# A two-layer streaming encoder on eight cores: the first chunks on two DMA queues, four biases by ScalarE, and three small reorderings

## The chip, the cores and the metric

One Trainium2 chip, all eight cores, one launch. The time is that of the slowest core, in device microseconds (us). Cores come in pairs (0 and 1, 2 and 3, ...) whose loads show in each other's rates.

## The reference

256 tokens of width 1024 go through two layers. Layer 0 mixes tokens by a gMLP, layer 1 by sliding-window attention with four chunks of 64 tokens; each is followed by PEER, which picks 16 experts for each of 8 heads by product keys and sums them.

```python
h = rmsnorm(x, norm_mix_g[0])
z = gelu(h @ w_in + b_in); u, v = split(z)          # 1024 -> 2 x 3072
sv = W_s @ layernorm(v) + b_s                       # per 128-token block, 8 groups, chunk-causal
x = x + (u * sv) @ w_out + b_out
x = x + peer_ffn(rmsnorm(x, norm_ffn_g[0]))         # u_table, v_table: 16384 experts x 1024
x = x + swa_mixer(rmsnorm(x, norm_mix_g[1]))        # q, k, v, T5 bias, sinks, softmax, w_o
x = x + peer_ffn(rmsnorm(x, norm_ffn_g[1]))
return rmsnorm(x, norm_out_g)
```

peer_ffn: q = h @ w_query; scores against 2 x 128 sub-keys for each head; top 16 of each half; top 16 of the 256 sums; softmax; out = sum of gelu(h . u[e]) * gate * v[e].

## The kernel before

Four even cores do the work, one 64-token chunk each. Core c handles its own chunk and the one ahead of it, 128 rows in all (the "window"), and a third chunk's v values alone (the "ext" part, needed by the spatial gating). The odd core of each pair (the "twin") runs the same program on zeros: its expert indices and its row numbers `pair_at` are shifted past the table's end, so that its indirect DMAs move nothing. Its plain DMAs do move their bytes.

All dense weights are cut into 124 chunks of 128 x 1024 floats (512 KB): 0 to 23 the v columns of w_in, four for each of six v groups; 24 to 47 the u columns; 48 to 71 w_out; 72 to 87 the first queries; 88 to 95 attention's q; 96 to 99 k and v; 100 to 107 w_o; 108 to 123 the second queries. They pass in order through `raw`, 18 buffers. The first `FIRST = 18` are loaded by SP, one plain DMA each (L401); the others come two at a time, as "pairs", by an indirect DMA from GpSimd (`pair(k)`, L452 to L465, rows of 8 KB). A pair waits until both of its buffers' chunks have been used (`pe_done`, or `lo_done` where only the split parts are used later). `PAIRS_EARLY` pairs, up to chunk 87, are issued ahead of the gathers of layer 0 (L493), the rest behind them (L500).

Chunks 0 to 71 are used in split precision: ScalarE copies a chunk into `w_hi` (`split_hi`, L523), VectorE subtracts for `w_lo` (`split_lo`, L751), five buffers each; TensorE makes three products for each half chunk (`three`, L1167). The same is done to the normed input: `hT_hi` on ScalarE (L539), `hT_lo` on VectorE (`evict_hT_lo`, L777 to L781). In the v part TensorE does, for each group, four chunks of `win_products`, then `add_bias` (L1172, a selecting product over 512 columns), then the ext products of the group (`ext_products`, L1197, narrow, on the raw chunk) and their bias (`ext_bias`, L1204); group 0's ext part is done behind group 1's window products, when `hT_ext` is there (VectorE's `turn_ext`, L982). Group g uses PSUM banks 4 + 2 (g mod 2) and the next; from group 2 on TensorE waits for the GELU of group g - 2 (L1419). ScalarE interleaves splits and GELUs by program order (L629 to L637), four chunks ahead.

Expert layers: slot by slot, GpSimd gathers one row of u and v for each token (1 MB a slot, L484), nine buffers `uv`; VectorE takes the dot product with h (L926), ScalarE the GELU, VectorE a diagonal matrix `diag` (L947), TensorE adds diag times v into PSUM (L1341 in layer 0 with 128 slots, L1347 in layer 1 with 64). The last three slots' rows are gathered in halves (`gather_halves`, L438): all three u halves, then all three v halves. In layer 1 ScalarE loads its Exp table (L707) ahead of the copy of the first query (`own_query_out(0)`, L714). `keep_busy` (L1375) makes products of ones that nobody reads, early in the program.

Of the kernel before, what the change touches and what calls it, by code (L numbers as in the profile page):

```python
# [29 lines left out]
P = 128  # L30
# [53 lines left out]
FIRST = RAW  # L84
# [7 lines left out]
WARM = (2, 3)  # L92

EXT_AT = 2
UV = 9
# [70 lines left out]
def build(nc, a, out):  # L166
    with ExitStack() as ctx:
# [105 lines left out]
        g0 = region(9 * KB)  # L273
        gb, = within(g0, g0 + 9 * KB, ("gb", [P, GB, 2, GROUP_DIM], F32))
# [49 lines left out]
        win_done = sem("win_done")  # L324
        first_piece_mm = sem("first_piece_mm")
# [64 lines left out]
        def _(sp):  # L390
            sp.dma_start(x[:], a["x_win"]).then_inc(x_in[0], DONE)
            sp.dma_start(ident[:], a["ident"]).then_inc(ident_in, DONE)
            sp.dma_start(gain_cols[:], a["gain_cols"]).then_inc(gain_cols_in, DONE)
            for n in range(FIRST):
                if n == EXT_AT:
                    sp.dma_start(x_ext[:], a["x_ext"]).then_inc(x_in[1], DONE)
                if n == AHEAD:
                    sp.dma_start(pair_at[:], a["pair_at"]).then_inc(pair_at_in, DONE)
# [11 lines left out]
            sp.dma_start(gain[:], a["ffn0"].partition_broadcast(P)).then_inc(gain_in, DONE)  # L410
            for i, g in enumerate(GROUP_ORDER):
# [25 lines left out]
        def _(pool):  # L437
            def gather_halves(layer):  # L438

                rows = a[f"experts{layer}"].rearrange("e (a d) -> (e a) d", a=2)  # L440
                slots = range(SLOTS[layer] - SPLIT, SLOTS[layer])
                for i, s in enumerate(slots):
# [4 lines left out]
                for i, s in enumerate(slots):  # L447
                    n = SLOT0[layer] + s
                    pool.indirect_dma_start(uv[:, n % UV, D:2 * D], None, rows, bass.IndirectOffsetOnAxis(
                        expert_uv[:, i, 1:2], 0), bounds_check=2 * EXPERTS - 1, oob_is_err=False).then_inc(uv_in[n % UV], DONE)  # L450

            def pair(k):  # L452
# [6 lines left out]
                else:  # L459
# [31 lines left out]

            pool.wait_ge(pair_row_done, 1)
            for k in range(PAIRS_EARLY):  # L493
                pair(k)

# [4 lines left out]
            for k in range(PAIRS_EARLY, PAIRS_IN):  # L500
# [11 lines left out]
        def _(act):  # L512
# [103 lines left out]

            def evict_usT(g):
# [11 lines left out]
            for i in range(PER_GROUP * V_GROUPS):  # L629
# [77 lines left out]
            nc.scalar.preload_act_table(ACT.Exp)  # L707
# [18 lines left out]
            own_query_out(0)  # L726
            act.wait_ge(rstd_done, N_FFN1 + 1)
# [16 lines left out]
        def _(dve):  # L744
# [31 lines left out]

            def evict_hT_lo(half):  # L777
                dve.wait_ge(hT_hi_done, half + 1)
                blocks = slice(half * HALF_BLOCKS, (half + 1) * HALF_BLOCKS)
                nc.vector.tensor_tensor(hT_lo[:, blocks, :], xT[:, blocks, :], hT_hi[:, blocks, :].bitcast(F32),  # L780
                                        ALU.subtract).then_inc(hT_lo_done, 1)  # L781
# [130 lines left out]
            def experts(layer):  # L912
# [3 lines left out]
                for s in range(SLOTS[layer]):  # L916
# [27 lines left out]
                    if s0 + s >= DIAGS:  # L944
# [3 lines left out]
                                            gate[:, s:s + 1], ALU.mult, ALU.mult).then_inc(diag_done, 1)  # L948
            dve.wait_ge(x_in[0], DONE)
# [15 lines left out]
            evict_hT_lo(0)  # L965
            scale_xT(1)
            split_lo(1)
            evict_hT_lo(1)
# [10 lines left out]
            dve.wait_ge(pair_at_in, DONE)  # L979
            nc.vector.tensor_copy(pair_row[:], pair_at[:]).then_inc(pair_row_done, 1)  # L980
# [185 lines left out]
        def _(pe):  # L1166
            def three(to, l_hi, l_lo, r_hi, r_lo, start, stop):  # L1167
                nc.tensor.matmul(to, l_hi, r_hi, start=start, stop=False)  # L1168
                nc.tensor.matmul(to, l_hi, r_lo, start=False, stop=False)  # L1169
                return nc.tensor.matmul(to, l_lo, r_hi, start=False, stop=stop)  # L1170

            def add_bias(to, row, start=False):  # L1172
# [614 lines left out]
```

## Time and profile before

| | |
|---|---|
| three runs | 717.85, 718.56, 731.02 us; median 718.56 |
| the profiled execution | 717.74 us, span of its slowest core (core 6) 716.0 us |
| even cores 0, 2, 4, 6 | spans 712.6, 713.1, 715.0, 716.0 us |
| odd cores 1, 3, 5, 7 | spans 661.4, 658.3, 655.4, 655.1 us |
| busy share of core 6's span | TensorE 82%, VectorE 73%, GpSimd 43%, ScalarE 28% |
| bytes by queue | GpSimd's (q0) 257.18 MB, SP's (q1) 20.07 MB |

All rows further below are from the profiled execution, of core 6 where no other core is named. A row of a timeline gives the start, the duration, the engine, the line, the operation, what it writes and reads, and in brackets the engine's idle time ahead of it with what ended it. Times in a row of several instructions are for all of them. TensorE's ends are modelled.

### The profile page before, as it was taken

The page shows a single profiled execution, that of the slowest core. Times are in us where ns is not written, and L with a number is a line of the kernel's source. Part 1 is how long each engine was busy: PE and PEld are TensorE (multiplying, and loading weights), DVE is VectorE, ACT ScalarE, POOL GpSimd, SP SyncE. Part 2 cuts the span into 40 slices and gives each one's busy share as a digit, 9 for nine tenths or more (in the row PEclk, how much of TensorE's full clock was granted, in tenths as well). Part 3 has the DMA queues.
Part 4 walks back from the last instruction along what each step waited for, and adds up shares of the span by engine and source line. Part 5 has one row for each costly group of instructions (what it writes and reads, how often), then busy time and mean ns, then how long its engine had stood idle before and what let it go on. Part 6 is the DMA issues. An engine that isn't in the chain of part 4 may idle for free.

```text
span 716.0 us, 7082 instructions; the slowest of 8 cores (655.1 to 716.0 us)
## 1 busy us (share of the span) xinstructions
PE 586.6 (82%) x2104; PEld 282.6 (39%) x2104; DVE 524.4 (73%) x1233; ACT 200.8 (28%) x437; POOL 304.9 (43%) x259
## 2 busy tenths in 40 slices
PE   7999999994999999687777878878995776666666
PEld 4677777773555544232222222222553231110111
DVE  6575799977968787786969687666236879787564
ACT  4655687643131303020020202001222030202001
POOL 0122443324544455364544535446224456646340
PEclk9999999997999999999999999999998796857665
DMA  8999899988999999999999999999988999999994
GB/s 252 342 359 403 330 358 332 331 303 286 425 421 420 422 422 419 423 421 421 422 421 421 422 420 422 422 419 418 420 341 309 427 418 423 420 421 422 420 421 193
DMA packets 43749, 277.68 MB, mean 388 GB/s; under 512 B 5760, under 2 KB 6272, under 8 KB 12864
## 3 DMA queue, kind: packets, MB, share of 16 engines
q0 software_dynamic: 36224, 257.18, 88.4%
q1 hardware_dynamic: 7488, 20.07, 8.3%
q8 instruction: 16, 0.26, 0.1%
q14 instruction: 21, 0.17, 0.1%
HBM read 276.97 MB, written 0.26 MB: 387 GB/s over the span
## 4 chain that ended last, share of the span: by engine, by line
DMA 33%; PE 30%; DVE 21%; issue 9%; ACT 3%; POOL 2%; SPq 1%; DVEq 0%; POOLq 0%; ACTq 0%
DMA uv<-experts,expert 27%; PE ps L1341 7%; DVE gain L926 6%; PE ps L1197 3%; PE ps L1168 3%; DMA raw<-pairs,pair_row 3%; PE ps L1170 3%; PE ps L1169 3%; PE ps L1232 2%; PE ps L1347 2%; DVE w_lo L751 2%; DMA uv<-experts,expert_uv 2%; DMA raw<-stream 2%; DVE diag L947 2%; PE ps L1279 2%
## 5 line engine op out<-in xcount | busy, mean ns | idle before, releaser
L484 POOL DMA_INDIRECT uv<-experts,expert x186 | 227.3, 1222 | 239.4 <-PE ps L1341 138.3
L1341 PE MATMUL ps<-uv,diag 128*128 128x512 f32 x512 | 247.2, 613 | 57.7 <-DVE diag L947 55.8
L926 DVE CUSTOM_DVE_ANT_0 gain<-uv,h_sb 128x1024 f32<-128x1024 f32 x192 | 234.5, 1221 | 53.6 <-DMA uv<-experts,expert 53.2
L1341 PEld LDWEIGHTS ps<-uv,diag 128*128 128x128 f32 x512 | 90.0, 190 | 197.3 <-DVE diag L947 129.4
L575 ACT ACTIVATE act_v<-dot 128x1 f32<-128x1 f32 x192 | 38.8, 202 | 358.6 <-DVE dot L926 358.4
L1347 PE MATMUL ps<-uv,diag 128*64 128x512 f32 x256 | 98.0, 865 | 50.0 <-DVE diag L947 48.3
L462 POOL DMA_INDIRECT raw<-pairs,pair_row x53 | 63.2, 1193 | 140.1 <-PE ps L1197 55.6
L751 DVE TENSOR_TENSOR w_lo<-raw,w_hi 128x1024 fp32r<-128x1024 f32 x72 | 85.2, 1218 | 27.2 <-ACT w_hi L523 26.5
L523 ACT ACTIVATE w_hi<-raw 128x1024 fp32r<-128x1024 f32 x72 | 75.4, 1059 | 26.7 <-PE ps L1170 19.2
L947 DVE TENSOR_SCALAR diag<-ident,act_v,gate 128x128 f32<-128x128 f32 x128 | 45.0, 351 | 34.0 <-ACT act_v L575 34.0
L1347 PEld LDWEIGHTS ps<-uv,diag 128*64 128x64 f32 x256 | 16.4, 172 | 126.2 <-DVE diag L947 120.5
L1168 PE MATMUL ps<-w_hi,hT_hi 128*128 128x512 f32 x96 | 39.2, 409 | 3.2 <-DVE hT_lo L780 1.8
L1169 PE MATMUL ps<-w_lo,hT_hi 128*128 128x512 f32 x96 | 37.5, 391 | 0.0
L1170 PE MATMUL ps<-w_hi,hT_lo 128*128 128x512 f32 x96 | 37.5, 391 | 0.0
L947 DVE TENSOR_SCALAR diag<-token_sum,act_v,gate 128x64 f32<-128x64 f32 x64 | 20.5, 320 | 16.7 <-ACT act_v L575 16.7
L1232 PE MATMUL ps<-raw,hT 128*128 128x256 f32 x128 | 32.5, 381 | 0.1
L1232 PEld LDWEIGHTS ps<-raw,hT 128*128 128x128 f32 x128 | 23.3, 190 | 10.3 <-issue 7.7
L1168 PEld LDWEIGHTS ps<-w_hi,hT_hi 128*128 128x128 f32 x96 | 18.0, 187 | 12.7 <-DVE w_lo L751 3.8
L1197 PE MATMUL ps<-raw,hT_ext 128*64 128x256 f32 x192 | 22.0, 382 | 0.2 <-DVE hT_ext L989 0.2
L1170 PEld LDWEIGHTS ps<-w_hi,hT_lo 128*128 128x128 f32 x96 | 18.0, 188 | 4.0
L1168 PE MATMUL ps<-w_hi,usT_hi 128*128 128x512 f32 x48 | 19.4, 405 | 0.0
L1169 PEld LDWEIGHTS ps<-w_lo,hT_hi 128*128 128x128 f32 x96 | 18.0, 188 | 3.3
(225 smaller groups left out, 550.5 us busy)
## 6 DMA issues: line engine op xcount, KB each, us to landing
raw<-stream SPq DMA_DIRECT2D x18, 512.0 KB, 15.0
gb<-ln_gb SPq DMA_DIRECT2D x8, 384.0 KB, 7.4
uv<-experts,expert POOLq DMA_INDIRECT x186, 16.4
keys<-keys SPq DMA_DIRECT2D x2, 1024.0 KB, 9.2
raw<-pairs,pair_row POOLq DMA_INDIRECT x53, 9.4
ws_rows<-ws_rows SPq DMA_DIRECT2D x1, 768.0 KB, 24.0
x_sb<-x_win SPq DMA_DIRECT2D x1, 512.0 KB, 4.0
ws<-ws SPq DMA_DIRECT2D x1, 512.0 KB, 14.7
```

What stands on the lines that cost most here:

```text
L462: pool.indirect_dma_start(raw[:, n % RAW:n % RAW + 2, :].rearrange("p a d -> p (a d)"), None, a["pairs"], bass.IndirectOffsetOnAxis(pair_r ...
L484: pool.indirect_dma_start(uv[:, n % UV, :], None, a[f"experts{layer}"], bass.IndirectOffsetOnAxis(expert[:, s:s + 1], 0), bounds_check=EXP ...
L523: nc.scalar.activation(w_hi[:, n % RING, :], raw[:, n % RAW, :], ACT.Copy).then_inc(hi_done, 1)
L751: nc.vector.tensor_tensor(w_lo[:, n % RING, :], raw[:, n % RAW, :], w_hi[:, n % RING, :].bitcast(F32), ALU.subtract).then_inc(lo_done, 1)
L926: nc.vector.tensor_tensor_reduce(gain[:], uv[:, r, 0:D], h[:], 1.0, 0.0, ALU.mult, ALU.add, dot[:, s:s + 1]).then_inc(dot_done, 1)
L947: nc.vector.tensor_scalar(diag[:, (s0 + s) % DIAGS, 0:cols], spread, act_v[:, s:s + 1], gate[:, s:s + 1], ALU.mult, ALU.mult).then_inc(dia ...
L1168: nc.tensor.matmul(to, l_hi, r_hi, start=start, stop=False)
L1169: nc.tensor.matmul(to, l_hi, r_lo, start=False, stop=False)
L1170: return nc.tensor.matmul(to, l_lo, r_hi, start=False, stop=stop)
L1232: mm = nc.tensor.matmul(ps[:, 2 + u % 2, 0:HEAD_COLS], hT[:, c, :], raw[:, n % RAW, i * HEAD_COLS:(i + 1) * HEAD_COLS], start=c == 0, stop ...
L1341: mm = nc.tensor.matmul(ps[:, ACC + half, :], diag[:, at_diag, :], uv[:, r, D + half * HALF:D + (half + 1) * HALF], start=s == 0, stop=last)
L1347: mm = nc.tensor.matmul(ps[j * OWN:(j + 1) * OWN, OWN_ACC, 0:QUARTER], diag[:, at_diag, 0:OWN], uv[:, r, D + j * QUARTER:D + (j + 1) * QUA ...
```

## The change

`FIRST` goes from 18 to 6, so that SP loads chunks 0 to 5 and pairs begin with chunk 6. The twins thus never load chunks 6 to 17; buffers 6 to 17 are zeroed beforehand, 6 to 8 by VectorE, 9 to 11 and 12 to 17 by GpSimd. `pair_at` moves up to SP's second DMA, and its cast to VectorE's first work. GpSimd issues three pairs, then does `evict_hT_lo` (which leaves VectorE), then clears the last six buffers and goes on with pairs. One pair more (chunks 88 and 89) is issued ahead of the gathers.

For v groups 2 to 5 SP loads the bias rows broadcast to 128 partitions (`bias_bc`, in the place of the later `gb`), ScalarE copies them into the group's two PSUM banks behind the GELU of group g - 2, and TensorE's products add to them; the selecting products of these groups go. SP loads `gb` only when this is done.

In `gather_halves` the order becomes u0, u1, v0, u2, v1, v2. In layer 1 five slots (56 to 60) get one or two `keep_busy` products each behind their own. The Exp table is loaded behind `own_query_out(0)`.

```diff
-FIRST = RAW
+FIRST = 6
+ZERO_DVE = (6, 9)
+ZERO_POOL = ((9, 12), (12, 18))
+WARM_END = 8
+PRESET = 2
@@ sync
             sp.dma_start(x[:], a["x_win"]).then_inc(x_in[0], DONE)
+            sp.dma_start(pair_at[:], a["pair_at"]).then_inc(pair_at_in, DONE)
...
+            for g in range(PRESET, V_GROUPS):
+                sp.dma_start(bias_bc[:, g - PRESET, :], a["bias_rows"][ROW_V + g].partition_broadcast(P)).then_inc(
+                    bias_bc_in, DONE)
             sp.wait_ge(hi_done, LOADS_AFTER)
...
+            sp.wait_ge(bias_set, V_GROUPS - PRESET)
             for i, g in enumerate(GROUP_ORDER):
@@ gpsimd, gather_halves: behind the u half of slot i
+                    if i:
+                        v_half(i - 1)
+                v_half(SPLIT - 1)
@@ gpsimd, main
-            for k in range(PAIRS_EARLY):
+            clear(*ZERO_POOL[0])
+            pool.wait_ge(pair_row_done, 1)
+            pool.wait_ge(pool_cleared, 1)
+            early = (ZERO_POOL[0][1] - FIRST) // 2
+            for k in range(early):
                 pair(k)
+            evict_hT_lo(0)
+            evict_hT_lo(1)
+            clear(*ZERO_POOL[1])
+            pool.wait_ge(pool_cleared, 2)
+            for k in range(early, PAIRS_EARLY):
+                pair(k)
+            pair(PAIRS_EARLY)
@@ scalar
+            def preset_v(g):
+                bank = 4 + 2 * (g % 2)
+                act.wait_ge(v_gelu, 2 * (g - 1))
+                nc.scalar.activation(ps[:, bank, :], bias_bc[:, g - PRESET, :], ACT.Copy)
+                for j in range(2):
+                    rows = slice(j * EXT, (j + 1) * EXT)
+                    ins = nc.scalar.activation(ps[rows, bank + 1, 0:V_PIECE],
+                                               bias_bc[rows, g - PRESET, j * V_PIECE:(j + 1) * V_PIECE], ACT.Copy)
+                ins.then_inc(bias_set, 1)
...
                     gelu_v(i // PER_GROUP - 1)
+                    if i == PER_GROUP:
+                        act.wait_ge(bias_bc_in, (V_GROUPS - PRESET) * DONE)
+                    if i // PER_GROUP + 1 < V_GROUPS:
+                        preset_v(i // PER_GROUP + 1)
...
-            nc.scalar.preload_act_table(ACT.Exp)
             own_query_out(0)
+            nc.scalar.preload_act_table(ACT.Exp)
@@ vector, first work
+            seq.add(nc.vector.memset(raw[:, ZERO_DVE[0]:ZERO_DVE[1], :], 0.0))
+            seq.wait()
+            dve.wait_ge(pair_at_in, DONE)
+            nc.vector.tensor_copy(pair_row[:], pair_at[:]).then_inc(pair_row_done, 1)
@@ tensor
-                if g >= 2:
-                    pe.wait_ge(v_gelu, 2 * (g - 1))
+                if g >= PRESET:
+                    pe.wait_ge(bias_set, g - PRESET + 1)
...
-                add_bias(ps[:, bank, :], ROW_V + g)
+                if g < PRESET:
+                    add_bias(ps[:, bank, :], ROW_V + g, stop=False)
...
+                    elif SLOTS[1] - WARM_END <= s < SLOTS[1] - SPLIT:
+                        keep_busy(1 + (s == SLOTS[1] - SPLIT - 1))
```

## Rows read from the trace of the kernel before

**Rows 1.** The page's chain that ended last, shares of the span by engine.

```profile
DMA 33%; PE 30%; DVE 21%; issue 9%; ACT 3%; POOL 2%; SPq 1%; DVEq 0%; POOLq 0%; ACTq 0%
```

**Rows 2.** The page's first line.

```profile
span 716.0 us, 7082 instructions; the slowest of 8 cores (655.1 to 716.0 us)
```

**Rows 3.** Timeline of the first 31 us.

```profile
0.81 0.53 POOL L490 MEMSET tail<- 128x512 f32 x1
...
4.82 0.69 DVE L950 CUSTOM_DVE_ANT_0 h_sb<-x_sb 128x512 f32<-128x512 f32 x1 [4.82 <-DMA x_sb<-x_win]
...
11.18 0.68 DVE L780 TENSOR_TENSOR hT_lo<-xT,hT_hi 128x512 fp32r<-128x512 f32 x1
...
17.81 1.06 ACT L523 ACTIVATE w_hi<-raw 128x1024 fp32r<-128x1024 f32 x1 [1.07 <-DMA raw<-stream]
...
23.92 1.23 DVE L751 TENSOR_TENSOR w_lo<-raw,w_hi 128x1024 fp32r<-128x1024 f32 x1 [0.52 <-ACT w_hi L523]
...
27.33 3.67 PE L1197 MATMUL ps<-raw,hT_ext 128*64 128x256 f32 x32 [0.23 <-DVE hT_ext L989]
30.29 1.13 POOL L462 DMA_INDIRECT raw<-pairs,pair_row  x1 [28.94 <-PE ps L1197]
```

**Rows 4.** Windows (last column: GB/s moved): three of core 6, then one of core 7.

```profile
2.00:10.00 8.00, 6.40 (x20) 2.76 (x18) 3.19 (x8) 2.11 (x6) 0.00 (x0) 1.00 0.94 247
10.00:20.00 10.00, 7.72 (x34) 5.30 (x33) 8.79 (x12) 6.76 (x11) 0.00 (x0) 1.00 0.98 320
36.00:40.00 4.00, 4.00 (x19) 3.28 (x19) 4.00 (x5) 3.30 (x6) 1.41 (x1) 1.00 1.03 423
...
10.00:20.00 10.00, 9.35 (x37) 5.83 (x35) 8.16 (x12) 6.72 (x10) 0.00 (x0) 0.96 1.01 329
```

**Rows 5.** DMA queues (packets, MB, share): 34.5 to 35, 40 to 44, 60 to 65 us.

```profile
q0 software_dynamic: 2, 0.02, 14.2%
...
q0 software_dynamic: 184, 1.34, 98.8%
q1 hardware_dynamic: 184, 0.02, 3.9%
...
q0 software_dynamic: 200, 1.45, 69.2%
q1 hardware_dynamic: 209, 0.62, 31.2%
```

**Rows 6.** Timeline of one v group, 50 to 61 us, TensorE and ScalarE.

```profile
50.74 0.40 PE L1175 MATMUL ps<-bias_hl,own_sum_r 128*128 128x512 f32 x1
...
51.07 3.67 PE L1197 MATMUL ps<-raw,hT_ext 128*64 128x256 f32 x32
...
54.57 0.60 PE L1204 MATMUL ps<-bias_rows,ident 128*64 128x256 f32 x4
55.10 0.50 PE L1168 MATMUL ps<-w_hi,hT_hi 128*128 128x512 f32 x1
55.22 0.60 ACT L612 ACTIVATE v_win<-ps 128x512 f32<-128x512 f32 x1 [3.16 <-PE ps L1204]
...
60.99 1.73 PE L1197 MATMUL ps<-raw,hT_ext 128*64 128x256 f32 x14
```

**Rows 7.** Timeline of the attention stage: a key product, and the Exp table.

```profile
510.95 1.99 PE L1557 MATMUL ps<-raw,hT 128*128 128x256 f32 x8 [0.49 <-DMA raw<-pairs,pair_row]
...
537.07 1.28 ACT L707 ACT_TABLE_LOAD   x1
```

**Rows 8.** The last slots: of layer 0, two of layer 1, a window (granted clock third from the right).

```profile
493.54 5.42 PE L1341 MATMUL ps<-uv,diag 128*128 128x512 f32 x12 [1.25 <-DMA uv<-experts,expert_uv]
...
690.50 1.08 PE L1347 MATMUL ps<-uv,diag 128*64 128x512 f32 x4 [1.40 <-DVE diag L947]
...
706.18 4.89 PE L1347 MATMUL ps<-uv,diag 128*64 128x512 f32 x12 [1.27 <-DMA uv<-experts,expert_uv]
...
690.00:706.00 16.00, 10.62 (x24) 1.58 (x24) 10.65 (x21) 1.52 (x8) 4.88 (x4) 0.61 0.99 404
```

More of the change, by code:

```diff
@@ L441, in gather_halves, with v_half @@
                 slots = range(SLOTS[layer] - SPLIT, SLOTS[layer])
+                def v_half(i):
+                    n = SLOT0[layer] + slots[i]
+                    pool.indirect_dma_start(uv[:, n % UV, D:2 * D], None, rows, bass.IndirectOffsetOnAxis(
+                        expert_uv[:, i, 1:2], 0), bounds_check=2 * EXPERTS - 1, oob_is_err=False).then_inc(uv_in[n % UV], DONE)
                 for i, s in enumerate(slots):
@@ L498, in _ @@
             gather_halves(0)
-            for k in range(PAIRS_EARLY, PAIRS_IN):
+            for k in range(PAIRS_EARLY + 1, PAIRS_IN):
                 pair(k)
@@ L1167, in three, with keep_busy, add_bias @@
             def three(to, l_hi, l_lo, r_hi, r_lo, start, stop):
[L1168 to L1172, printed above, removed]
+                nc.tensor.matmul(to, l_hi, r_hi, start=start, stop=False, skip_group_check=True)
+                nc.tensor.matmul(to, l_hi, r_lo, start=False, stop=False, skip_group_check=True)
+                return nc.tensor.matmul(to, l_lo, r_hi, start=False, stop=stop, skip_group_check=True)
+            def keep_busy(times):
+                for _ in range(times):
+                    nc.tensor.matmul(ps[:, 6, 0:QUARTER], ones[:].broadcast_to([P, P]), ones[:].broadcast_to([P, QUARTER]),
+                                     start=True, stop=True, skip_group_check=True)
+            def add_bias(to, row, start=False, stop=True):
                 select = own_sum_r[:, row:row + 1].broadcast_to([P, P])
-                return nc.tensor.matmul(to, select, bias_hl[:], start=start, stop=not start)
+                return nc.tensor.matmul(to, select, bias_hl[:], start=start, stop=stop, skip_group_check=True)
             def win_products(n, q, bank):
@@ L1197, in ext_products @@
                         mm = nc.tensor.matmul(ext_to(j, bank), hT_ext[:, c, :], raw[:, n % RAW, ext_cut(j, i)],
-                                              start=c == 0, stop=False, skip_group_check=True)
+                                              start=c == 0 and n < PRESET * PER_GROUP,
+                                              stop=False, skip_group_check=True)
                 return mm
@@ L1373, in experts @@
                                 own_score(u)
-            def keep_busy(times):
-                for _ in range(times):
-                    nc.tensor.matmul(ps[:, 6, 0:QUARTER], ones[:].broadcast_to([P, P]), ones[:].broadcast_to([P, QUARTER]),
-                                     start=True, stop=True, skip_group_check=True)
             pe.wait_ge(consts_set, 2)
@@ L1491, in _ @@
             for half in range(HALVES):
-                add_bias(ps[:, ACC + half, :], ROW_OUT + half, start=True)
+                add_bias(ps[:, ACC + half, :], ROW_OUT + half, start=True, stop=False)
             for i in range(SG_GROUPS):
```

34 lines of the change are left out of this document (16 added, 18 removed).

## Prediction

> **What bounds the kernel now.** I began with the page's chain of waits [rows 1]. DMA, TensorE and VectorE share it, so no single engine holds the whole span, and each edit has to be priced in its own stage. The cores end up to 61 us apart [rows 2], the even ones last: the odd ones skip nearly all gathers, so a cost on them matters only through the memory that they share with their neighbour.
>
> Then I read the timeline of the first 31 us [rows 3]. The v part of the input projection is at first fed by chunks from SP: ScalarE waits for chunk 4 until 17.81, VectorE ends the low part of chunk 7 at 25.15 (23.92 + 1.23), and 2.18 us later, at 27.33, the first narrow "ext" products run. From there TensorE is the bound of the v part: it has work without a gap, and one group lasts 9.92 us, from 51.07 to 60.99 [rows 6]. So whatever delays 27.33 moves everything behind it, and whatever shortens a v group shortens the run. The expert layers end on gathers (DMA share 0.99 in the last 16 us of them, [rows 8]) and pass a shift on.
>
> **The start (FIRST from 18 to 6: odd cores skip from the 7th chunk on).** What it is after shows in [rows 4]: core 6 gets 320 GB/s while core 7 reads 329, and 423 once core 7 reads less. But on the even cores chunks 6 to 11 now come as three pairs from GpSimd's queue, which wait for nothing but cleared buffers and row numbers, and so beside SP's chunks 0 to 5, which TensorE needs first.
>
> How two queues share is in [rows 5]: in 40 to 44 us both moved 184 packets, though GpSimd's carried 1.34 MB and SP's 0.02; in 60 to 65 it was 200 and 209, with 1.45 and 0.62 MB. Packets alternate, and bytes go by packet size. A pair has rows of 8 KB and a chunk of SP's rows of 4 KB, so SP gets a third while pairs are queued.
>
> The sum. SP's order up to chunk 4 is 512 + 64 + 16 KB, chunks 0 and 1, 256 KB, chunks 2 and 3, 27, 256 and 64 KB, chunk 4: 3.85 MB. Chunk 5 makes 4.37. Before, 8 us x 247 GB/s are 1.98 MB by 10 us, and at 320 chunk 4 is through at 15.8; ScalarE took it at 17.81, so landing costs 2.0 us. After, the row numbers follow x, which had landed at 4.82; the first pair is issued near 5.4. The first pair of before had its first two packets 4.4 us behind its issue (30.29 to about 34.7, [rows 3, 5]), so pairs flow from 10 us. From 10 to 20 us 3.20 MB move: SP 1.07 (to 3.04), pairs 2.13 of their 3.15. By 20 us the odd core has its 5.4 MB (six chunks, small tensors, bias rows) and the rate goes to 423: the pairs' last 1.01 MB takes 3.6 us, and SP stands at 3.55. Pairs 3 to 5 wait until six more chunks are cleared: the memset of 512 columns took 0.53 us [rows 3], twelve times that is 6.4, from about 14 to 20.4, and first bytes come 4.4 later, at 24.9. In the gap SP alone finishes chunk 4 at 24.3 and stands at 4.10; chunk 5 follows at a third, 26.8, and has landed at 28.8. Its high part (1.06) and three low parts (1.25 each) end at 33.6, and 2.18 later the narrow products start, at 35.8 in place of 27.33: **+8.5 us**.
>
> Bounds: if the pairs cost SP nothing, chunk 5 stays where it is and chunks 6 and 7 are there already, which takes 0.7 off. With sharing, but 423 GB/s from 10 us on, chunk 5 lands at 25.1: +4.8. With no gap between the two batches of pairs it lands at 31.4: +11.1. I take +8.5, since the equal packet counts are the firmest rows here.
>
> The other additions at the start lie under this wait. VectorE's memset of three chunks (six times 0.53, 3.2 us) and the cast of the row numbers end near 5.3, half a microsecond behind x's landing. hT_lo moves behind the pairs' issue on GpSimd (1.13 us each and some gap, so until 9.4 to 11), and there takes between 0.53 (the memset of as many columns) and, as a far end, twice VectorE's 0.68: the first product comes at most 0.7 us later, which is nothing where chunk 2 (2.44 MB in SP's order) lands at 16.4. Without that cover it costs the 0.7. The Trainium skill (SBUF — State Buffer, section Who interferes with whom) says that a VectorE instruction with two SBUF inputs and a GpSimd one that reads SBUF block each other fully. By it hT_lo would first wait for the low part of chunk 0, and the start would slip by 0.7 to 1.2 us in the rival without sharing, 713.7 in place of its 712.5; with the wait for chunk 2 the sum stays. No run of before shows a tensor operation on GpSimd.
>
> **The v part (ScalarE writes the biases of four groups).** Each of them loses the wide bias product, 50.74 to 51.07, and the narrow ones, 54.57 to 55.10 [rows 6]: 0.86 us, of which some 0.2 is the change between tile shapes and may stay. Four times 0.67 to 0.86 is 2.7 to 3.4; I take **-3.0**. ScalarE gains a copy of 512 columns (0.60, as its GELU of that width) and two of 256, under 0.60 each and taken as 0.4: 1.4 us a group. It lies in idle time, 3.16 us of it ahead of that GELU. TensorE now waits for a copy that follows the GELU of two groups back: done near 57.6 where the group starts at 65.0 (55.10 + 9.92). Queued behind it on ScalarE are the splits, which run up to five chunks ahead. If that cover were gone it would cost 4 x 1.4 = 5.6 us. The broadcast rows (1 MB) come on SP behind chunk 5 and before the first GELU; the first three gain loads now wait for the last copy and are used only in the next part.
>
> **The pair of chunks 88 and 89 before the gathers.** In the attention stage one row waited 0.49 us for a chunk [rows 7], and there is 1 MB less ahead of it now, 2.5 us at 423 GB/s. Between 0 and -2.5; I take **-0.5**, that wait, because TensorE has its own work up to it. Earlier the pair is hidden: it is issued when the last split chunk is done, and lands before the first gather.
>
> **Order of the halves.** At the end of layer 0 TensorE waits for a v half until 493.54 and then has three slots in 5.42 us, to 498.96 [rows 8]. A half is 1.25 us at 423 GB/s. The v halves now come at 492.3, 494.8 and 496.1, and at 1.8 us a slot the last ends at 498.4: **-0.5** (between 0 and -1.1). In layer 1 the same wait ends at 706.18, and three slots in 4.89 us end at 711.07. The reordered slots start at 704.9, 707.4 and 708.7. A short slot is 1.08 us (the row at 690.50), but the granted clock of these 16 us is 0.61 on the mean. If the six products added behind the five slots before keep it at 2.4 GHz, the end is 709.8 (-1.3); at 1.2 GHz, with twice the time a slot, 711.4 to 711.6 (+0.5). I take **-0.9**. The added products lie in the 1.40 us that TensorE waits for diag in a slot.
>
> **The Exp table behind the first query's copy.** The load takes 1.28 us from 537.07 [rows 7], and the copy came behind it. Between 0 and -1.3; I take **-0.5**, as the products that feed the copy run beside the first part of the load. The load then lies beside the turns and scores.
>
> **Sum.** +8.5 - 3.0 - 0.5 - 0.5 - 0.9 - 0.5 = +3.1. The profiled execution took 717.74 us (span 716.0 and 1.7 around it): 720.8. It lies 0.8 under the median of the three runs, 718.56, and against that the forecast is **721.7 us**, which is no change as far as a measurement can tell: that is about 2%, 14.4 us.
>
> **Rivals.** (1) The pairs don't hurt SP's chunks: start -0.7, total -6.1, **712.5**. For it speaks the gain in rate when the odd core is quiet; against it the equal packet counts. (2) Slower: the two batches of pairs run end to end, so that SP has a third until chunk 5: start +11.1, total +5.7, **724.3**. It decides if the fourth pair's first bytes come before 23.6 us; for it speaks that only an estimate of GpSimd's clearing stands between. (3) The skipping doesn't give what it says, and the even core stays at 320 GB/s after 20 us. Then SP gets 107 until the pairs end at 24.7, chunk 5 lands at 34.4: start +14, total +8.6, **727.2**. Against it is the 423 of [rows 4].
>
> **How the numbers follow.** Forecast 0.52, rival 1 0.28, rival 2 0.12, rival 3 0.08. The small terms move each case by some 4 us, so the range is 709 to 729; the forecast's own is 717 to 726. Faster by over 2% means under 704.2; with every small term at its far end rival 1 is 708.3, so 0.03. Slower by over 2% means over 732.9, which rival 3 passes only without the v part's gain and with its 5.6 us of copies on the path: 0.04. Within: 0.93.
>
> **What would show it.** Right: equal packet counts of both queues between 10 and 24 us; ScalarE waiting for chunks 4 and 5 until 26 and 29; the first narrow products near 36; v groups some 9.2 us apart; no 0.5 us wait in the attention row; the last three slots apart from each other. Wrong: narrow products before 30 us (rival 1), or v groups still 9.9 apart (the second term).

## The result and the profile after

The changed kernel takes 726.37 us (median of four runs, 725.54 to 728.21) beside 719.17 for the kernel before on the same chip: 1.011 times as long, 95% interval 1.008 to 1.014. By the bound of 2% that is no change, as forecast, but it is 4.7 us over the 721.7 predicted, and the interval shows a loss. The profiled execution took 728.21 us; its slowest core is core 2. The fence has the page's first line and its chain by engine, which answer to [rows 2] and [rows 1].

```profile
span 726.4 us, 7089 instructions; the slowest of 8 cores (653.6 to 726.4 us)
...
PE 36%; DMA 32%; DVE 19%; issue 8%; ACT 2%; POOL 1%; SPq 1%; DVEq 0%; POOLq 0%; ACTq 0%
```

To see where the time went I cut the run of each even core (before, then after; us) at events that both traces have.

| stretch | core 0 | core 2 | core 4 | core 6 | mean change | predicted |
|---|---|---|---|---|---|---|
| start to first narrow products | 26.01, 40.74 | 27.39, 43.35 | 27.84, 36.67 | 27.33, 38.97 | +12.8 | +8.5 |
| from there to layer 0's first gather | 140.66, 138.10 | 140.52, 138.12 | 140.50, 138.12 | 140.49, 138.19 | -2.4 | -3.0 |
| from there to layer 0's last add to x | 333.11, 332.58 | 332.82, 333.40 | 333.31, 333.21 | 333.04, 332.78 | -0.1 | -0.5 |
| from there to layer 1's first gather | 41.05, 39.54 | 41.35, 39.53 | 41.07, 39.55 | 42.34, 39.54 | -1.9 | -1.0 |
| from there to the last activation into h_sb | 167.59, 167.65 | 166.87, 167.85 | 168.11, 167.04 | 168.61, 166.93 | -0.4 | -0.9 |

The changes sum to +8.0; the medians differ by 7.2, and by 7.8 without the one run of the kernel before that fell in a slower state of the chip (731.02 us). All stretches are from one profiled execution each, and that of the changed kernel was the slowest of its four. The loss is all in the first row. The timeline of core 2 answers to [rows 3]:

```profile
1.27 2.67 POOL L512 MEMSET raw<- 128x3072 f32 x1
...
5.87 1.14 POOL L481 DMA_INDIRECT raw<-pairs,pair_row  x1 [1.93 <-DVE pair_row L1000]
...
11.04 1.23 DVE L805 TENSOR_TENSOR w_lo<-raw,w_hi 128x1024 fp32r<-128x1024 f32 x1 [1.47 <-ACT w_hi L562]
11.61 1.78 POOL L517 TENSOR_TENSOR hT_lo<-xT,hT_hi 128x512 fp32r<-128x512 f32 x1 [2.03 <-ACT hT_hi L578]
...
12.92 1.56 DVE L805 TENSOR_TENSOR w_lo<-raw,w_hi 128x1024 fp32r<-128x1024 f32 x1
...
13.61 2.02 POOL L517 TENSOR_TENSOR hT_lo<-xT,hT_hi 128x512 fp32r<-128x512 f32 x1 [0.21 <-ACT hT_hi L578]
15.57 5.22 POOL L512 MEMSET raw<- 128x6144 f32 x1
16.08 0.39 PE L1218 MATMUL ps<-w_hi,hT_lo 128*128 128x512 f32 x1
20.72 0.47 PE L1216 MATMUL ps<-w_hi,hT_hi 128*128 128x512 f32 x1 [4.26 <-DVE w_lo L805]
...
21.58 1.02 POOL L481 DMA_INDIRECT raw<-pairs,pair_row  x1 [0.79 <-POOL raw L512]
...
32.35 0.80 PE L1216 MATMUL ps<-w_hi,hT_hi 128*128 128x512 f32 x1 [3.01 <-DVE w_lo L805]
...
36.13 0.80 PE L1216 MATMUL ps<-w_hi,hT_hi 128*128 128x512 f32 x1 [0.84 <-DVE w_lo L805]
37.57 0.63 PE L1216 MATMUL ps<-w_hi,hT_hi 128*128 128x512 f32 x1
...
43.35 1.95 PE L1252 MATMUL ps<-raw,hT_ext 128*64 128x256 f32 x16
```

The first pairs are issued at 5.87 (predicted 5.4) and the fourth at 21.58 (predicted 20.4). TensorE waits 4.26 us for chunk 2 and 3.01 for chunk 4, and from 32.35 on its products take 0.63 to 0.80 us where 0.39 (the row at 16.08) is their length at full clock. The windows of core 2 (granted clock third from the right) and its two queues in 14 to 18 us, then in 18 to 22:

```profile
34.00:38.00 4.00, 3.16 (x8) 1.96 (x7) 3.15 (x3) 3.98 (x5) 0.00 (x0) 0.50 0.63 249
38.00:42.00 4.00, 4.00 (x11) 3.14 (x10) 3.57 (x11) 1.27 (x2) 0.00 (x0) 0.51 0.02 6
```

```profile
q0 software_dynamic: 129, 0.93, 75.9%
q1 hardware_dynamic: 126, 0.39, 30.7%
...
q0 software_dynamic: 140, 1.03, 76.0%
q1 hardware_dynamic: 140, 0.22, 16.5%
```

Both queues move the same number of packets, GpSimd's with 0.93 MB and SP's with 0.39, as [rows 5] had it. In 18 to 22 us the counts are equal again, but SP's small tensors with short rows are on, and it moves 0.22 MB of 1.25, a sixth. And while ScalarE and VectorE split chunks 5 to 7, the clock is at 1.2 GHz (0.50): TensorE had stood idle for chunks.

The v part answers to [rows 6]; ScalarE on core 2:

```profile
61.84 0.60 ACT L660 ACTIVATE ps<-bias_bc 128x512 f32<-128x512 f32 x1
62.38 0.76 ACT L663 ACTIVATE ps<-bias_bc 64x256 f32<-64x256 f32 x2
...
70.20 0.60 ACT L651 ACTIVATE v_win<-ps 128x512 f32<-128x512 f32 x1 [2.49 <-PE ps L1252]
...
79.47 0.60 ACT L651 ACTIVATE v_win<-ps 128x512 f32<-128x512 f32 x1 [2.49 <-PE ps L1252]
```

The GELUs of two groups are now 9.27 us apart in place of 9.92, and the 1.36 us of copies lie in ScalarE's idle time. In the attention part the wait for a chunk of [rows 7] is gone. The last slots of layer 1 and their window answer to [rows 8]:

```profile
715.80 1.08 PE L1403 MATMUL ps<-uv,diag 128*64 128x512 f32 x4
716.81 1.99 PE L1223 MATMUL ps<-ones 128*128 128x512 f32 x4
718.73 2.79 PE L1403 MATMUL ps<-uv,diag 128*64 128x512 f32 x12
...
706.00:722.00 16.00, 15.52 (x42) 3.93 (x40) 9.75 (x21) 3.13 (x9) 0.15 (x1) 0.85 0.69 280
```

The added products fill the time between the slots, the clock is 0.85 in place of 0.61, and three slots take 2.79 us in place of 4.89. The 4.89 is core 6; over the four cores of the kernel before the three slots took 3.53 to 4.89 us. The slots stand apart from each other, as forecast, on cores 0 and 4; on core 2 they follow without a gap.

### The profile page after: what moved, and what is told of

Its sections match the earlier page's. It is cut to its first block, busy times and chain, and to the rows that moved or that the text cites. A ratio compares the mean times of both kernels' runs of the same rounds, so it can differ in the third digit from the quotient of the medians.

```text
span 726.4 us, 7089 instructions; the slowest of 8 cores (653.6 to 726.4 us)
## 1 busy us (share of the span) xinstructions
PE 593.4 (82%) x2096; PEld 286.3 (39%) x2096; DVE 526.4 (72%) x1232; ACT 205.5 (28%) x449; POOL 319.0 (44%) x269
## 4 chain that ended last, share of the span: by engine, by line
PE 36%; DMA 32%; DVE 19%; issue 8%; ACT 2%; POOL 1%; SPq 1%; DVEq 0%; POOLq 0%; ACTq 0%
DMA uv<-experts,expert 26%; PE ps L1397 9%; DVE gain L974 5%; DMA raw<-stream 4%; PE ps L1216 3%; PE ps L1403 3%; PE ps L1252 3%; PE ps L1288 3%; PE ps L1217 3%; PE ps L1218 3%; DVE w_lo L805 2%; DMA uv<-experts,expert_uv 2%; PE ps L1335 2%; DVE diag L995 2%; PE ps L1223 1%
## 5 line engine op out<-in xcount | busy, mean ns | idle before, releaser
L503 POOL DMA_INDIRECT uv<-experts,expert x186 | 223.9, 1204 | 240.8 <-PE ps L1397 139.0
L1403 PE MATMUL ps<-uv,diag 128*64 128x512 f32 x256 | 94.8, 839 | 46.0 <-DVE diag L995 45.2
L481 POOL DMA_INDIRECT raw<-pairs,pair_row x59 | 69.8, 1183 | 133.1 <-DVE w_lo L805 48.6
L1216 PE MATMUL ps<-w_hi,hT_hi 128*128 128x512 f32 x96 | 41.6, 433 | 11.5 <-DVE w_lo L805 10.7
L1218 PE MATMUL ps<-w_hi,hT_lo 128*128 128x512 f32 x96 | 39.7, 414 | 0.0
L1217 PE MATMUL ps<-w_lo,hT_hi 128*128 128x512 f32 x96 | 39.7, 413 | 0.0
L1216 PEld LDWEIGHTS ps<-w_hi,hT_hi 128*128 128x128 f32 x96 | 19.2, 200 | 21.5 <-DVE w_lo L805 9.1
L1217 PEld LDWEIGHTS ps<-w_lo,hT_hi 128*128 128x128 f32 x96 | 19.5, 203 | 3.7
L1216 PE MATMUL ps<-w_hi,usT_hi 128*128 128x512 f32 x48 | 19.4, 405 | 0.0
```

The lines of the kernel that those rows point to most:

```text
L481: pool.indirect_dma_start(raw[:, n % RAW:n % RAW + 2, :].rearrange("p a d -> p (a d)"), None, a["pairs"], bass.IndirectOffsetOnAxis(pair_r ...
L503: pool.indirect_dma_start(uv[:, n % UV, :], None, a[f"experts{layer}"], bass.IndirectOffsetOnAxis(expert[:, s:s + 1], 0), bounds_check=EXP ...
L1216: nc.tensor.matmul(to, l_hi, r_hi, start=start, stop=False, skip_group_check=True)
L1217: nc.tensor.matmul(to, l_hi, r_lo, start=False, stop=False, skip_group_check=True)
L1403: mm = nc.tensor.matmul(ps[j * OWN:(j + 1) * OWN, OWN_ACC, 0:QUARTER], diag[:, at_diag, 0:OWN], uv[:, r, D + j * QUARTER:D + (j + 1) * QUA ...
```

## Experiments

Each time below is a median, with the ratio to the kernel before on the same chip. "Chunk 5 taken" is the start of ScalarE's high part of it, a mean over the even cores: 19.4 us before, 31.9 after. The narrow products start at 27.1 before and 39.9 after, in the same mean.

**The start alone** (the kernel before with FIRST = 6, the cleared buffers, the early pairs and hT_lo on GpSimd; none of the other edits).

> The kernel before with only the new start (6 chunks from SP, three pairs at once, cleared buffers, hT_lo on GpSimd). Theory: the whole shift of the narrow products, +9 to +16 us by core, comes through to the end: 11 to 14 us over the kernel before, near 731. Rival 1: the term as predicted, +8.5, near 727. Rival 2 (later stages win a part back, because loads run further ahead behind a late start): +6 to +8.

Measured: 727.12 us, 1.0132 (1.0107 to 1.0157). Core 2, ScalarE's chunks 4 and 5 and the first narrow products:

```profile
25.53 1.06 ACT L545 ACTIVATE w_hi<-raw 128x1024 fp32r<-128x1024 f32 x1 [0.73 <-DMA raw<-stream]
...
27.42 2.96 ACT L545 ACTIVATE w_hi<-raw 128x1024 fp32r<-128x1024 f32 x3 [0.83 <-DMA raw<-stream]
...
35.62 3.22 PEld L1213 LDWEIGHTS ps<-raw,hT_ext 128*64 128x64 f32 x32 [0.36 <-issue]
```

The narrow products come at 34.3 to 35.6, a mean of 35.0: +7.9. That is near the term as predicted (35.8), not the 37 to 43 of the changed kernel, and the time is that of this run's rival 1. So an edit that isn't part of the start delays the start by 5 us more.

**The start put back** (the changed kernel with 18 chunks from SP, hT_lo on VectorE and pairs behind them).

```
-FIRST = 6
+FIRST = RAW
...
-            clear(*ZERO_POOL[0])
             pool.wait_ge(pair_row_done, 1)
...
-                nc.gpsimd.tensor_tensor(hT_lo[:, blocks, :], xT[:, blocks, :], ...
+                nc.vector.tensor_tensor(hT_lo[:, blocks, :], xT[:, blocks, :], ...
```

> The changed kernel with the start of the kernel before (18 chunks from SP, hT_lo on VectorE, pairs only behind them); the four preset groups, the pair before the gathers, the order of the halves, the added products and the Exp table stay. Theory (all of the loss is made before the first narrow products, and the other edits are worth in full what the trace of the changed kernel shows of them: -2.3 in the v part, -0.2 in layer 0, -1.5 to -2.8 between layer 0's end and layer 1's first gather, -0.4 behind it): 4.5 to 5.5 us under the kernel before, near 714; narrow products at 26 to 28 us as before. Rival (part of these gains is only slack that a late start gives to loads that run ahead of TensorE): 2 to 3 us under the kernel before, and less than 1 us between layer 0's end and layer 1's first gather.

Measured: 734.4 us, 1.0228 (1.0206 to 1.025): slower than either kernel, which neither theory had. The narrow products do start at 26.2 to 27.5. One row of the waits of core 6 shows where the time goes:

```profile
ACT ps L642 <- DMA bias_bc<-bias_rows: 21.6, 1, 21.6
```

The broadcast bias loads now stood on SP behind chunk 17, and pairs took turns with them. ScalarE waited 21.6 us for them, with all splits queued behind that wait; the stretch from the narrow products to the first gather took 157.7 to 159.9 us in place of 140.5. The bias loads, which the prediction had put down as free, were now suspected of the missing 5 us too.

**Late bias loads** (the changed kernel; on SP, ahead of them):

```
+            sp.wait_ge(hi_done, FIRST)
             for g in range(PRESET, V_GROUPS):
                 sp.dma_start(bias_bc[:, g - PRESET, :], ...
```

> The changed kernel, with SP issuing the four broadcast bias loads only when the high part of chunk 5 is done. Theory (these loads, 1 MB on each of the eight cores in rows of 2 KB, keep the odd cores reading until 21.5 us in place of 17.5 and take turns with the last of chunk 5, and that is why the narrow products came at 37 to 43 in the changed kernel and at 34 to 36 with the start alone): chunk 5 is taken at 26 to 28, narrow products at 34 to 36, bias rows still there before the first GELU has ended, time 721 to 722.5. Rival 1 (the bias loads have nothing to do with it, and the difference is one of profiled executions): as the changed kernel, 725 to 727. Rival 2 (the rows now come too late and hold ScalarE, as in the run with the start put back): over 727.

Measured: 723.51 us, 1.0069 (1.0046 to 1.0092). Chunk 5 is taken at 28.6 (27.8 to 29.4) in place of 31.9, the narrow products start at 36.6 (35.6 to 37.9) in place of 39.9, and ScalarE doesn't wait for the rows. So the theory holds in its direction, with 3.4 of the 4.7 us by which chunk 5 is later than with the start alone; chunk 5, the narrow products and the time come 0.6 to 1.0 behind its ranges. By time the run is hardly told apart from the changed kernel (the intervals, 1.0046 to 1.0092 and 1.008 to 1.014, overlap). Rival 1, a chance of one execution, would need the same chance twice: in the run with filling products below, where the bias loads stand as in the changed kernel, chunk 5 is taken at 32.0 again. The odd cores show the one half of it: core 3 still reads 338 GB/s at 18 to 20 us and 172 at 20 to 22 in the changed kernel, 12 and 0 with the start alone. The other half, on the even core itself, is in the queues of core 2 of the changed kernel, in 26 to 30 us:

```profile
q0 software_dynamic: 168, 1.25, 74.2%
q1 hardware_dynamic: 175, 0.43, 27.4%
```

By their sizes in the trace 97 of SP's 175 packets are rows of 2 KB and 57 rows of 4 KB, so rows of bias go beside the last rows of chunk 5, which is taken only at 33.76. With the start alone and with late bias loads SP has no row of 2 KB in that window of core 2. No run separates the two halves. The Trainium skill (DMA: Bandwidth & Descriptors, section Queues, rings and completion order) has a ring of its own for each of a core's DMA engines in a queue; by that, one engine can be at a later tensor while another still moves an earlier one. It fits the mixed packets, but no run here looks at single engines.

The 1.3 us that are left against the start alone I can't assign: here the odd cores read their bias rows from about 21 us on (core 3: 304 GB/s at 22 to 24), which may be it.

**Rows of 4 KB** (as the last run, and the first three pairs as six indirect DMAs of one chunk each, with row numbers 2r and 2r+1).

```
+                for j in range(2):
+                    pool.indirect_dma_start(raw[:, FIRST + 2 * k + j, :], None,
+                                            a["pairs"].rearrange("r (a d) -> (r a) d", a=2),
+                                            bass.IndirectOffsetOnAxis(half_row[:, k, j:j + 1], 0), ...
```

> As the run with late bias loads, but the first three pairs are fetched in rows of 4 KB, two indirect DMAs a pair, six in place of three. Theory (queues alternate packet by packet, a packet is a row): SP gets half of the bytes in place of a third while the pairs are queued; chunks 4 and 5 are taken some 2 to 3 us earlier than in that run, narrow products at 32 to 33.5, time 1.5 to 2.5 us under that run, although hT_lo comes up to 4 us later behind the longer issue. Rival (the queues share by bytes, or the pairs take a fixed share of the engines): chunk 5 not earlier than in that run, narrow products not earlier or as much later as hT_lo is.

Measured: 722.5 us, 1.0055 (1.0032 to 1.0077), not told apart from the last run by its time. The queues of core 2 in 14 to 18 us:

```profile
q0 software_dynamic: 166, 0.61, 51.0%
q1 hardware_dynamic: 165, 0.43, 35.6%
```

The counts stay equal when the rows are halved, and the bytes even out: the pairs go from 0.91 MB in the run with late bias loads (127 packets, beside 123 with 0.36 MB of SP's) to 0.61. So the queues take turns by rows, whatever their length, and the rival, shares by bytes or a fixed share, is excluded. But both queues together move less, 1.04 MB in place of 1.27, and SP gains only 0.07. Chunk 4 is taken 1.4 us earlier than in the run before (24.5 to 25.9), chunk 5 1.4 earlier (27.1) and the narrow products 2.2 earlier (34.4): the direction is the theory's, the size about half of the 2 to 3 us, partly because SP's own rows in this stretch are not all of 4 KB (0.43 MB in 165 packets is 2.6 KB each).

**Pairs behind chunk 3** (the changed kernel; GpSimd does hT_lo first and issues pairs when chunk 3 has landed).

```
+            evict_hT_lo(0)
+            evict_hT_lo(1)
+            pool.wait_ge(raw_in[3], DONE)
             for k in range(early):
                 pair(k)
-            evict_hT_lo(0)
-            evict_hT_lo(1)
```

> The changed kernel, but GpSimd first does hT_lo and issues the first three pairs only when chunk 3 has landed. Theory (the pairs take SP's turns while chunks 2 to 5 are on the way): chunk 5 has landed by 20 us in place of 31 to 34, chunks 6 and 7 by 25, the narrow products start near 30 us in place of 37 to 43, and the time is 716 to 718, some 9 us under the changed kernel. Rival (GpSimd's own work, the clearing and hT_lo, or the chunks that now come through GpSimd's queue set the start): narrow products not before 36 us, time within 3 us of the changed kernel.

Measured: 718.93 us, 1.0016 (0.9988 to 1.0045). On core 2:

```profile
16.60 1.14 POOL L481 DMA_INDIRECT raw<-pairs,pair_row  x1 [1.74 <-DMA raw<-stream]
...
20.40 1.06 ACT L563 ACTIVATE w_hi<-raw 128x1024 fp32r<-128x1024 f32 x1 [1.19 <-DMA raw<-stream]
...
25.20 2.01 ACT L563 ACTIVATE w_hi<-raw 128x1024 fp32r<-128x1024 f32 x2 [3.73 <-DMA raw<-pairs,pair_row]
...
32.21 3.67 PE L1253 MATMUL ps<-raw,hT_ext 128*64 128x256 f32 x32
```

Chunk 5 is taken at 20.4 and chunks 6 and 7 at 25.2, as the theory had it. The sharing with the pairs is thus the main cause, and GpSimd's own work isn't: its clearing still takes 5.24 us here. The bias loads stand as in the changed kernel and do chunk 5 no harm that shows while no pairs are on the way. But the narrow products start at 31.9 to 33.8 and not near 30: they now wait for chunks 6 and 7, and meanwhile the clock falls from 1.00 (24 to 26 us) to 0.50 (28 to 30 us).

**Filling products** (the changed kernel, with 4, 2, 3 and 1 products into an unread bank ahead of those of chunks 2, 3, 4 and 5).

```
+                    keep_busy(FILL.get(n, 0), 0)
                     win_products(n, q, bank)
```

> The changed kernel with ten filling products on TensorE ahead of the products of chunks 2 to 5 (4, 2, 3 and 1), into a bank that nothing reads, so that TensorE doesn't stand idle while it waits for chunks. Theory (part of the late start is the 1.2 GHz clock on which chunks 5 to 7 were multiplied, 1.28 us for three products in place of 0.7): each of their six triples 0.6 us shorter on the slowest core, narrow products 2.5 to 3 us earlier there, time 2 to 3 us under the changed kernel. Rival (only the arrival of the chunks sets the start): narrow products within 0.5 us of the changed kernel's, no difference in time.

Measured: 724.43 us, 1.0087 (1.0063 to 1.0111); the interval overlaps that of the changed kernel. The trace tells more. Windows of core 2, which answer to those of the changed kernel above:

```profile
34.00:38.00 4.00, 3.66 (x16) 3.05 (x17) 3.96 (x9) 3.47 (x4) 0.00 (x0) 1.00 0.64 255
38.00:42.00 4.00, 4.00 (x35) 2.55 (x35) 1.81 (x5) 0.00 (x0) 0.37 (x1) 1.00 0.00 1
```

From chunk 5's high part to the narrow products it is 6.91 us on each of the four cores, where the changed kernel has 6.91, 9.59, 6.92 and 8.55. So from chunk 5 on the clock cost core 2 2.7 us, core 6 1.6 and the other two nothing. Chunk 5 itself comes as late as in the changed kernel (32.0).

**Early bias loads** (the start put back, with the four loads ahead of chunk 10 on SP).

```
+                if n == 10:
+                    for g in range(PRESET, V_GROUPS):
+                        sp.dma_start(bias_bc[:, g - PRESET, :], ...
                 sp.dma_start(raw[:, n, :], a["stream"][n]).then_inc(raw_in[n], DONE)
```

> The start put back as before (18 chunks from SP), all other edits kept, but the four broadcast bias loads go ahead of chunk 10 on SP in place of behind chunk 17. Theory (in the earlier run with the start put back only these loads were late, at 53.8 us, and held ScalarE for 21.6 us and through it TensorE; in the changed kernel the other edits are worth about 5 us): narrow products at 26 to 28, bias rows there by 30, v groups 9.27 apart, 4.5 to 5.5 us under the kernel before, 712.5 to 714. Rival (the gains behind the v part come only with a late start): 2 to 3 us under the kernel before.

Measured: 717.44 us, 0.9997 (0.9967 to 1.0027): neither. The bias rows are in time, but from the narrow products to the first gather it is 140.0 to 141.9 us and not 138.1; one GELU of the v part is 12.4 to 15.7 us behind the one before it. Three waits of ScalarE on core 2 say why:

```profile
42.37 1.06 ACT L545 ACTIVATE w_hi<-raw 128x1024 fp32r<-128x1024 f32 x1 [2.38 <-DMA raw<-stream]
...
46.82 1.06 ACT L545 ACTIVATE w_hi<-raw 128x1024 fp32r<-128x1024 f32 x1 [3.40 <-DMA raw<-stream]
...
51.46 1.06 ACT L545 ACTIVATE w_hi<-raw 128x1024 fp32r<-128x1024 f32 x1 [3.58 <-DMA raw<-stream]
```

SP's chunks behind the bias rows meet the pairs that GpSimd issues from 29.44 on, and the queues share as before, in 38 to 42 us:

```profile
q0 software_dynamic: 141, 1.02, 63.8%
q1 hardware_dynamic: 138, 0.51, 34.0%
```

It is the mechanism of the start again, 20 us later.

**Held pairs** (the kernel with early bias loads, and ahead of GpSimd's first pair):

```
             pool.wait_ge(pair_row_done, 1)
+            pool.wait_ge(raw_in[15], DONE)
             for k in range(PAIRS_EARLY):
```

> The run with the start put back and early bias loads, but GpSimd issues its first pair only when chunk 15 has landed. Theory (in that run chunks 13 to 17 came late, because from 34 us on pairs took three quarters of the bytes from SP, which still had them and had lost 1 MB of time to the bias loads; the wait ate the v part's gain): no wait of ScalarE for a chunk between 30 and 60 us, v groups 9.27 apart from the third on, 138.2 us from the first narrow products to the first gather, time 713.5 to 715, some 4 us under the kernel before. Rival (the stream is too slow for the shorter groups however it is ordered): chunks still late, now those of the pairs, and 716 to 718.

Measured: 712.45 us (711.26 to 712.81), 0.9905 (0.9881 to 0.993): better than both kernels, and as the theory had it. The narrow products start at 27.1, the stretch behind them is 138.13 to 138.21 us on every even core. One part of the expectation was wrong: a chunk is still late, now one of a pair, and the GELUs are not evenly apart (one 11.7 to 11.9 us behind the last), but ScalarE runs ahead of TensorE by enough to hide it:

```profile
46.74 1.06 ACT L546 ACTIVATE w_hi<-raw 128x1024 fp32r<-128x1024 f32 x1
52.85 2.01 ACT L546 ACTIVATE w_hi<-raw 128x1024 fp32r<-128x1024 f32 x2 [5.05 <-DMA raw<-pairs,pair_row]
```

**The Exp table ahead of the first query's copy again** (held pairs otherwise).

> The run with held pairs, with the Exp table loaded ahead of the first query's copy again. Theory (as predicted, -0.5 for the order; the stretch from layer 0's end to layer 1's first gather was 39.5 us with both edits and 40.95 with the pair put back, so at most a tenth of a microsecond is left for the table): that stretch 0 to 0.2 us longer, no difference in time. Rival (the whole 1.28 us of the load lies on the path): 40.8 us in that stretch, time 1.3 us more.

Measured: 713.21 us, 0.9923 (0.9895 to 0.9951); by time not told apart. The stretch from layer 0's end to layer 1's first gather is 40.10 and 40.13 us on two cores, 41.40 and 41.42 on the others, where held pairs has 39.55 (three cores) and 40.87. So the order is worth 0.55 us, the predicted 0.5; my expectation of nothing was wrong. Core 4:

```profile
532.79 0.26 ACT L743 ACTIVATE std<-ps,eps 128x1 f32<-128x1 f32 x1 [2.23 <-PE ps L1335]
533.07 1.28 ACT L745 ACT_TABLE_LOAD   x1
534.37 0.38 ACT L752 ACTIVATE q_sb<-ps 128x256 f32<-128x256 f32 x1
```

With the load behind it the copy still waits 0.76 us for TensorE, so of 1.28 us about half is won. The second value, 1.3 us higher, turns up in kernels with and without either edit: there the value products of the attention run at a granted clock of 0.57 (core 6 of held pairs, the window 519 to 523). It comes and goes with single executions.

**The pair of chunks 88 and 89 behind the gathers again** (early bias loads otherwise).

> The run with the start put back and early bias loads, with the pair of chunks 88 and 89 again behind layer 0's gathers. Theory (it makes most of the stretch between layer 0's end and layer 1's first gather shorter, 1.5 to 2.8 us in the changed kernel): that stretch 1.5 to 2.5 us longer, the wait of 0.5 us in the attention part back, time 1.5 to 2.5 us more. Rival (as predicted: only the wait of 0.49 us is to be had, the rest came from the Exp table or from elsewhere): 0.5 us.

Measured: 719.22 us, 0.9998 (0.9974 to 1.0022), beside 0.9997 without this edit: no difference in time. The stretch is 40.94 to 40.97 us on all four cores, 1.4 over the 39.55 at full clock. TensorE waits twice for a chunk there, 0.24 and 0.48 us on core 4, and its loads of weights three times, 0.93, 0.32 and 0.88. The kernel before has 41.05 to 41.07 on two cores with the order of the Exp table besides, worth 0.55, which leaves 0.95 for the pair. So the edit is worth about 0.9 to 1.4 us by these rows, not 0.5.

**No added products**, and **no order of the halves** (each: early bias loads otherwise).

> The run with the start put back and early bias loads, without the six added products in the last slots of layer 1. Theory (as predicted: they hold the clock, and the halves' order alone would be worth little in layer 1): the last three slots at 1.2 GHz, 1.5 to 2 us later. Rival (the slots before the end are not held by the clock, since TensorE waits for diag in each): within 0.5 us of that run.

> The run with the start put back and early bias loads, with the v halves again behind all u halves. Theory (as predicted): 0.5 us more at the end of layer 0 and 0.4 to 1.3 more at the end of layer 1, 1 to 1.8 us in all. Rival (the changed kernel's stretches from first gather to the layer's end were only 0.2 and 0.4 us shorter, so the order is worth less): under 0.6 us in all.

Measured: 718.13 us, 0.9982 (0.9953 to 1.0012), and 717.81, 0.9987 (0.9959 to 1.0016), beside 717.44. Neither edit shows in the time. Over the 16 us that end 1.6 us ahead of the last activation into h_sb, core 6's clock is 0.71 without the added products and 0.89 with them. With them each of the last three slots takes 1.08 us on all four cores; without them at least one of the three takes 1.8 to 2.0 on every core. So they do hold the clock, but with them the last slots wait for their rows. The stretch to layer 0's end is 333.12 to 333.47 us with the halves in the old order and 332.73 to 332.84 in the new: 0.55 us, though over all kernels that have the new order it spreads from 332.3 to 333.6. For layer 1 the stretches (167.2 to 168.7 with both, 167.4 to 169.1 without the products, 167.3 to 167.9 with the old order) spread by more than the terms. What the two edits bring there in time stays open.

## Why the prediction came out too low

- **The start was the term that failed: +8.5 predicted, +12.8 measured.** The first part of its reasoning held: packets alternate, SP gets near a third of the bytes while most of its rows are of 4 KB (0.39 of 1.32 MB in 14 to 18 us), the rate rises when the odd core is done. With the start alone the narrow products come at 35.0 us against 35.8 forecast, and the time is 727.12 where 718.13 and 8.5 make 726.6. That closeness is in part luck: the odd cores were quiet from about 17.5 us, since their bias rows were not there, where the sum had 20; SP got not a third but 0.26 of 1.67 MB in 18 to 22 us (core 2), while its short rows were on; chunk 5 was taken at 27.2 and not 28.8; and from there to the narrow products it was 7.8 us and not 7.0. Rival 1 is excluded by the narrow products. Rival 3 is too: core 2 moved 415 to 419 GB/s from 22 to 34 us, with its neighbour quiet. Rival 2 has the lateness (chunk 5 as late as 33.8) but not its reason: the fourth pair was issued at 21.58, its first packets came at 25.8 to 26.6 on the four cores, behind 23.6 us, and between the two batches there was a gap.
- **The step that failed is "the broadcast rows (1 MB) come on SP behind chunk 5".** Position in the queue was taken as enough. The runs show that chunk 5 is 4.7 us later with the other edits than with the start alone, and 3.4 of that come back when these loads wait for it. They lie on the odd cores too, which the sum had counted as quiet by 20 us (measured: about 21.5): core 2 moved 312 GB/s in 18 to 22 us, with the start alone 418. And they took more than half of SP's turns while the last rows of chunk 5 were on the way (97 rows beside 57 in 26 to 30 us), where the sum gave SP's whole third to chunk 5. The gap between the batches, 1.3 us in the sum, was 0.5 to 2.2 us, and 0.7 to 2.0 with the start alone, so it isn't what differs. Of the 4.1 us by which the narrow products come behind 35.8, chunk 5 (31.9, not 28.8) makes 3.1.
- **A term was missing: the clock.** The sum had TensorE at full speed behind chunk 5. After waits of 3 to 4 us it ran at 1.2 GHz behind chunk 5 on two of four cores, which cost up to 2.7 us, on the very core that ended last, and 1.0 us in the mean of the four (8.0 us from chunk 5 to the narrow products, not 7.0).
- **hT_lo on GpSimd was hidden, as forecast.** It took 1.78 and 2.02 us, over the far end of 1.36, and VectorE's split beside it 1.56 in place of 1.23; the first product came at 13.45, and then TensorE waited 4.26 us for chunk 2. The trace agrees with the rule of the Trainium skill cited ahead (SBUF — State Buffer, section Who interferes with whom), that the two block each other fully. In the run with rows of 4 KB, on core 2, VectorE was idle beside hT_lo, and its two halves took 2.51 us, 1.26 each (first row below). On core 6 hT_lo took as long, and VectorE's split beside it took 4.26 in place of 1.23: it ended at 18.60, 1.10 behind hT_lo's end, as if it had waited for that.

```profile
14.72 2.51 POOL L522 TENSOR_TENSOR hT_lo<-xT,hT_hi 128x512 fp32r<-128x512 f32 x2
...
14.34 4.26 DVE L815 TENSOR_TENSOR w_lo<-raw,w_hi 128x1024 fp32r<-128x1024 f32 x1 [1.61 <-ACT w_hi L572]
14.99 2.51 POOL L522 TENSOR_TENSOR hT_lo<-xT,hT_hi 128x512 fp32r<-128x512 f32 x2
```

In the changed kernel the first half of hT_lo is 0.52 us longer than 1.26, with a split of VectorE's still running for its first 0.66 us; the second half is 0.76 longer, with 0.87 of a split. That, too, is one waiting for the other, to within 0.15 us.

- **The v part: -3.0 forecast, -2.4 measured,** 0.65 us a group for four groups. It is the lower end (2.7) less a little, as if the change of tile shapes had stayed. But it is had only where the stream runs ahead; with early bias loads it was all lost to late chunks.
- **The small terms:** the pair and the table together -1.0 forecast and -1.9 measured (one slow-clock episode in the kernel before is 0.3 of that mean); the halves and the added products -1.4 forecast, -0.5 measured, within the spread. The pair alone is worth 0.9 to 1.4 and not the 0.5 of the one wait that the row showed: loads of weights waited too.
- So the forecast of no change within 2% held, though the loss at the start is 4.3 us larger and the gains in sum 0.6 smaller than thought: the range was wide enough. The 726.37 us lie just above the forecast's own 717 to 726, between rivals 2 and 3, and by time alone would speak for one of them; only the traces exclude their reasons. The other half of the change is a gain: without the new start, and with the bias rows and pairs put where they don't meet SP's chunks, it is 0.9905.

## What to carry to other kernels

When a stream is fed by two DMA queues, count rows and not bytes: whatever is queued with longer rows takes the larger part, and a load that nobody needs yet delays one that is waited for, even from behind it. Give such a load, or the second queue, a wait on the chunk that has to come first; with the start put back and the bias loads early, one wait of that kind took the time from 0.9997 to 0.9905 of the kernel before. Skipping part of the stream on the odd cores did raise the even cores' rate (core 2: 330 GB/s in 20 to 22 us, 414 in 22 to 24), but while pairs were queued most of the bytes went to chunks that are needed later than SP's (1.25 of 1.68 MB in 26 to 30 us).

## What the hardware showed that was not expected

- GpSimd's first packets came about 5 us behind the issue of the first pair (issued at 5.87 to 6.47, first packets between 11.0 and 12.0 us on the even cores), a little more than the 4.4 of [rows 3, 5].
- GpSimd's subtraction of 128x512 took 1.26 us with VectorE idle (rows of 4 KB, core 2) and up to 2.04 beside its splits (filling products, core 5), where VectorE took 0.68 [rows 3].
- A long memset on GpSimd held back one of VectorE's instructions. `diag` of the ext part (128x128) took 0.28 us in the kernel before. In the changed kernel it began during the clearing on all eight cores, took 0.37 to 4.25 us and ended within 0.1 us of the clearing's end; VectorE's splits beside the clearing kept their 1.23 on the even cores. It cost nothing there, because the high part of chunk 3 was not ready. Core 4:

```profile
16.35 5.22 POOL L512 MEMSET raw<- 128x6144 f32 x1
18.84 2.81 DVE L1021 TENSOR_SCALAR diag<-ident,ext_ssq 128x128 f32<-128x128 f32 x1
```

- The granted clock of TensorE fell to 0.50 behind waits of 3 to 4 us at the start of the changed kernel, and ten products that nobody reads kept it at 1.00 on three of four cores.
